# Channel-major residual without transposes in a hybrid decoder trunk, second group in three tiles of 368 columns

## The chip, the cores and the metric

The kernel runs on the 8 NeuronCores of one Trainium2 chip, one launch. Each core takes one of the 8 prompts and 16 of the 128 decoding sequences, with no traffic between cores. The metric is device time in microseconds of the slowest core, as the median of several executions.

## The reference

One layer, then a final norm. A core has T = 2128 positions (16 meta tokens, 2048 prompt tokens, 64 decoding tokens) of 1024 channels:

```
x = x + 0.5 * (silu(rmsnorm(x, g1) @ w1g) * (rmsnorm(x, g1) @ w1u)) @ w1d         # d_ff 2816
z = rmsnorm(x, gm) @ w_in + b_in                                                  # 1536 wide
c = silu(layernorm(depthwise_causal_conv31(z[:, :512] * sigmoid(z[:, 512:1024]))))
q = (trailing means over 2/4/8/16 positions of z[:, 1024:] - z[:, 1024:]) @ w_pool * scale
x = x + concat(c, q) @ w_out + b_out
x = x + 0.5 * (silu(rmsnorm(x, g2) @ w2g) * (rmsnorm(x, g2) @ w2u)) @ w2d
y = rmsnorm(x, gf)                                                                # meta tokens dropped
```

The last 30 inputs of the convolution and the last 15 of the pooling are outputs too.

## The kernel before

The positions are cut into two groups: G = 0 with 1024 columns in tiles of 512 and 512, G = 1 with 1104 columns in tiles of 368, 368 and 368 (`TILES`). Weights are loaded by POOL with a cast to bf16 into a ring of 11 buffers (`cast_load`). The order of all work is written out by hand, once for each engine, and the engines meet by semaphores.

**Token-major parts.** The residual x is kept with positions on the partitions, in 17 blocks of 128 positions (the last has 80), each of 1024 channels in f32 in one of six staging buffers; between stages it lies in DRAM as `xr`. A down projection (`down`, L540) and the output projection (`out`, L582) have 128 positions of the activations as the standing operand and 512 columns of weights as the moving one; a block needs two such halves, of 22 matmuls in `down` and 8 in `out`. VectorE adds each half from PSUM to the staging buffer (`residual`, L974). When both halves are in, ScalarE's `deviation` stores the block and takes the sum of squares with the accumulator of an activation (L738), then Ln (L740) and Exp (L742) of one number per position. VectorE multiplies with that and with the gain (`normalise`, L964; for the last norm `finish`, L1207).

**Channel-major parts.** Gate, up and input projections (`unit`, L502 and L507) want channels on the partitions: weights stand, and 512 or 368 columns of `xT` move. So TensorE transposes every normalised block in 8 pieces (`transpose`, L594) and ScalarE copies them from PSUM to `xT` (`evacuate`, L771). There are 51 such blocks, 17 for each of three norms. Convolution taps (L1008), LayerNorm passes (`ln_scale` L1101, `ln_shift` L1107), and pooling sums run on VectorE with channels on the partitions.

**Order.** A stage of TensorE: feed-forward 1 of G = 0 (gate and up, then down), of G = 1, with the input projection of G = 0 between; input projection of G = 1; output projection of G = 0; feed-forward 2 gate and up of G = 0; its down, beside which the LayerNorm of G = 1 runs (`ln_second`, `beside_second`); output projection of G = 1; gate and up of G = 1; its down; end. In a down stage and in an output stage two PSUM buffers `psd` alternate: a matmul group waits in `free_d` for the residual of the group before the last. LayerNorm steps on ScalarE are `ln_copies`, `ln_mean`, `ln_std` (an Ln and an Exp) and `ln_out` (four silus, L820); Ln and Exp share a table of functions, silu needs another, and each change is an ACT_TABLE_LOAD.

SP loads the blocks of x in the order of use, as staging buffers come free, and POOL adds the output bias to `xr` in DRAM (`add_bias`). ScalarE issues the stores of `xr`. The last block of all is finished in two halves (`first_half`, `last_block`, `last_half`).

Of the kernel before, what the change touches and what calls it, by code (L numbers as in the profile page):

```python
# [6 lines left out]
F32 = mybir.dt.float32  # L7
# [4 lines left out]
D = 1024  # L12
# [23 lines left out]
BLOCKS = (tuple(range(0, 8)), tuple(range(8, 17)))  # L36
NB = 17

C_BIN, C_BDW, C_LNG, C_LNB, C_PSC, C_WDW = 0, 12, 16, 20, 24, 28
NCONST = C_WDW + CONV_W * 4  # L40
# [5 lines left out]
NSTG = 6  # L46
NBO = 4
NXN = 3
# [6 lines left out]
LN_AT = (4, 3)  # L55
# [17 lines left out]
def rows_of(b):  # L73
    return min(128, T - b * 128)


def group_of(b):
    return 0 if b < 8 else 1


def local(b):
    return b * 128 - COL0[group_of(b)]


def segments(b):

    out = []
    c = b * 128
    end = c + rows_of(b)
    while c < end:  # L90
        if c < NMETA:
            e = min(end, NMETA)
            out.append(("meta", c, c - b * 128, e - c))
        elif c < PT:
            e = min(end, PT)
            out.append(("p", c - NMETA, c - b * 128, e - c))
        else:
            e = end
            out.append(("s", c - PT, c - b * 128, e - c))
        c = e  # L100
    return out


def blocks_in(G, t):

    c, n = TILES[G][t]
    return [b for b in BLOCKS[G] if local(b) < c + n and local(b) + rows_of(b) > c]


def halves(G):  # L110

    b0, b1 = BLOCKS[G][-2:]
    return [(b, i) for b in BLOCKS[G][:-2] for i in range(2)] + [(b0, 0), (b1, 0), (b0, 1), (b1, 1)]

# [28 lines left out]
def down_seq(f, G):  # L143
    return [("d", f, b, i) for b, i in halves(G)]
# [11 lines left out]
def q_seq(G):  # L156
    return [("q", G, t, g) for t in range(len(TILES[G])) for g in range(4)]


DSEQ_PE = (down_seq(0, 0) + cv_seq(0) + q_seq(0) + down_seq(0, 1) + cv_seq(1) + [("o", b, h) for b in BLOCKS[0] for h in range(2)]  # L160
           + q_seq(1) + down_seq(1, 0) + [("o", b, h) for b in BLOCKS[1] for h in range(2)] + down_seq(1, 1))
# [25 lines left out]
def sg_users():

# [1326 lines left out]
```

## Time and profile before

| | us |
|---|---|
| median of the runs | 1175.55 |
| lowest run | 1175.27 |
| the profiled execution | 1175.59 |
| its span, from the first to the last instruction, on the slowest core | 1174.0 |
| spans of all cores | 1170.1 to 1174.0 |

The span is what the rows below cut up; the profiled execution lasted 1.6 longer. The granted clock of TensorE was 0.993 to 0.998 on the eight cores. A row of the timeline has its start and duration in us, then engine, line, operation, output and inputs and the count of instructions merged; in brackets the idle time before it and what ended that.

### The profile page before, as it was taken

Reading aid. Unit: us, or ns where it says so; the run is one execution under the profiler, and the core shown is the slowest. Engines: PE = TensorE matmul, PEld = TensorE weight load, DVE = VectorE, ACT = ScalarE, POOL = GpSimd, SP = SyncE. Lnnn points to the kernel's source line nnn. Section 1 sums busy time; section 2 is a strip of 40 time slices with the busy share of each in tenths; the row PEclk is TensorE's granted clock in tenths of the full one; section 3 lists DMA queues with packets and bytes.
Section 4 is the critical chain, followed back from the end, with each engine's and each line's share of the span. In section 5 each row is a group of like instructions: output and inputs, shape, how many; then the busy total and the mean of one; then the engine's idle time right before and its main releaser. Section 6 shows DMA issues by size and latency. Waiting matters only on the chain.

```text
span 1174.0 us, 18745 instructions; the slowest of 8 cores (1170.1 to 1174.0 us)
## 1 busy us (share of the span) xinstructions
PE 1151.2 (98%) x6356; PEld 606.1 (52%) x6356; DVE 658.3 (56%) x769; ACT 409.2 (35%) x747; POOL 98.0 (8%) x176
## 2 busy tenths in 40 slices
PE   5999999999999999999999999999999999999997
PEld 4444444445566666444655444444444666666443
DVE  3133223542999999835377889999466322222222
ACT  6268511224313211243665313211476411111212
POOL 1100000010111110000100111111000100000000
PEclk8999999999999999999999999999999999999999
DMA  8999943259856564323996998666348994444231
GB/s 204 192 214 200 212 84 76 108 125 202 140 108 109 108 106 71 84 105 96 197 158 200 219 138 126 108 119 124 114 113 284 214 159 73 72 73 69 78 90 51
DMA packets 44474, 156.26 MB, mean 133 GB/s; under 512 B 5760, under 2 KB 6912, under 8 KB 44352
## 3 DMA queue, kind: packets, MB, share of 16 engines
q0 software_dynamic: 24848, 89.63, 46.6%
q1 hardware_dynamic: 13200, 43.55, 12.2%
q10 hardware_dynamic: 6336, 21.87, 4.8%
q8 instruction: 57, 0.93, 0.3%
q14 instruction: 33, 0.27, 0.1%
HBM read 209.50 MB, written 36.37 MB: 209 GB/s over the span
## 4 chain that ended last, share of the span: by engine, by line
PE 96%; DMA 2%; ACT 1%; issue 1%; SPq 0%; DVE 0%; ACTq 0%; DVEq 0%; POOLq 0%
PE psg L502 30%; PE psu L507 30%; PE psd L540 28%; PE psd L582 5%; PE pst L594 2%; DMA sb_stg<-xp 1%; DMA sb_w<-wgu 1%; ACT sb_xa L820 0%; PE psd L602 0%; PE psu L614 0%; PE psg L613 0%; PE psd L559 0%; ACT sb_xa L771 0%; DVE sb_stg L974 0%; SPq L1350 0%
## 5 line engine op out<-in xcount | busy, mean ns | idle before, releaser
L540 PE MATMUL psd<-sb_w,sb_h 128*128 128x512 bf16 (+1 forms) x1496 | 326.1, 379 | 0.0
L957 DVE TENSOR_TENSOR sb_h<-psu,sb_sg 128x368 bf16<-128x368 f32 (+1 forms) x220 | 131.7, 599 | 244.1 <-PE psu L507 226.6
L703 ACT ACTIVATE sb_sg<-psg 128x368 f32<-128x368 f32 (+1 forms) x220 | 115.6, 525 | 412.0 <-PE psg L502 389.1
L540 PEld LDWEIGHTS psd<-sb_w,sb_h 128*128 128x128 bf16 (+1 forms) x1496 | 147.6, 99 | 171.7
L502 PE MATMUL psg<-sb_xb,sb_w 128*128 128x368 bf16 x1200 | 211.5, 319 | 0.3 <-ACT sb_sg L712 0.3
L507 PE MATMUL psu<-sb_xb,sb_w 128*128 128x368 bf16 x1200 | 211.5, 319 | 0.0
L502 PE MATMUL psg<-sb_xa,sb_w 128*128 128x512 bf16 x800 | 190.3, 381 | 5.4 <-ACT sb_xa L771 3.0
L507 PE MATMUL psu<-sb_xa,sb_w 128*128 128x512 bf16 x800 | 189.4, 380 | 0.0
L738 ACT ACTIVATE sb_xn<-sb_stg 128x1024 bf16<-128x1024 f32 (+1 forms) x67 | 70.7, 1055 | 237.9 <-DVE sb_stg L974 231.6
L507 PEld LDWEIGHTS psu<-sb_xb,sb_w 128*128 128x128 bf16 x1200 | 117.4, 98 | 69.6
L502 PEld LDWEIGHTS psg<-sb_xb,sb_w 128*128 128x128 bf16 x1200 | 117.1, 98 | 70.3 <-issue 0.7
L974 DVE SCALAR_TENSOR_TENSOR sb_stg<-psd,sb_stg 128x512 f32<-128x512 f32 (+1 forms) x102 | 70.2, 690 | 139.5 <-PE psd L540 119.9
L1008 DVE SCALAR_TENSOR_TENSOR sb_xa<-sb_u,sb_consts,sb_xa 128x1024 f32<-128x1024 bf16 x104 | 129.1, 1277 | 0.0
L502 PEld LDWEIGHTS psg<-sb_xa,sb_w 128*128 128x128 bf16 x800 | 77.8, 98 | 96.4 <-issue 7.0
L507 PEld LDWEIGHTS psu<-sb_xa,sb_w 128*128 128x128 bf16 x800 | 78.5, 98 | 95.0 <-issue 1.1
L1008 DVE SCALAR_TENSOR_TENSOR sb_xb<-sb_u,sb_consts,sb_xb 128x1040 f32<-128x1040 bf16 x96 | 119.8, 1294 | 0.0
L1289 POOL DMA_DIRECT2D sb_w<-wgu x88 | 47.0, 541 | 600.4 <-PE psu L507 364.4
L964 DVE SCALAR_TENSOR_TENSOR sb_xn<-sb_stg,sb_rs,sb_gb 128x1024 bf16<-128x1024 f32 (+1 forms) x51 | 65.3, 1282 | 54.9 <-ACT sb_rs L742 52.1
L1289 POOL DMA_DIRECT2D sb_w<-wd x44 | 23.5, 534 | 289.8 <-PE psu L507 282.3
L1207 DVE SCALAR_TENSOR_TENSOR sb_stg<-sb_stg,sb_rs,sb_gb 128x1024 f32<-128x1024 f32 x16 | 20.5, 1284 | 29.3 <-ACT sb_rs L742 29.3
L594 PE MATMUL pst<-sb_ident,sb_xn 128*128 128x128 bf16 (+1 forms) x392 | 30.1, 221 | 6.6 <-DVE sb_xn L964 6.4
L594 PEld LDWEIGHTS pst<-sb_ident,sb_xn 128*128 128x128 bf16 (+1 forms) x392 | 26.0, 100 | 17.0 <-issue 7.3
(117 smaller groups left out, 565.1 us busy)
## 6 DMA issues: line engine op xcount, KB each, us to landing
sb_w<-wgu POOLq DMA_DIRECT2D x88, 512.0 KB, 14.9
sb_w<-wd POOLq DMA_DIRECT2D x44, 512.0 KB, 5.2
xr<-sb_stg ACTq DMA_DIRECT2D x32, 512.0 KB, 4.4
sb_stg<-xr SPq DMA_DIRECT2D x32, 512.0 KB, 5.3
sb_stg<-xp SPq DMA_DIRECT2D x30, 512.0 KB, 10.2
xr<-bout POOLq DMA_DIRECT2D x16, 512.0 KB, 8.8
sb_w<-win POOLq DMA_DIRECT2D x12, 512.0 KB, 16.9
yp<-sb_stg SPq DMA_DIRECT2D x8, 512.0 KB, 2.6
```

Of the source, the lines that this page charges most:

```text
L502: ins = e.matmul(psg[pair][:, 0:N], lhsT=gu_w(n, 0, kc), rhs=xT[G][:, kc, c0:c0 + N], start=(kc == 0), stop=(kc == KC - 1))
L507: ins = e.matmul(psu[pair][:, 0:N], lhsT=gu_w(n, 1, kc), rhs=xT[G][:, kc, c0:c0 + N], start=(kc == 0), stop=(kc == KC - 1))
L540: ins = e.matmul(psd[DNO[x] % 2][0:rows, :], lhsT=h[:, j, c0:c0 + rows], rhs=flat_w(n0, flat), start=(j == 0), stop=(j == JC - 1))
L582: ins = e.matmul(psd[DNO[x] % 2][0:rows, :], lhsT=lhs, rhs=w, start=(k == 0), stop=(k == KC - 1))
L594: ins = e.transpose(out=pst_of(v)[:, kc, 0:rows], in_=xn_t[n % NXN][0:rows, kc * 128:(kc + 1) * 128], identity=ident[0:rows, 0:rows])
L703: e.activation(out=dst[:, 0:N], in_=psg[UNIT_NO[u] % 2][:, 0:N], func=AF.Silu).then_inc(a_g.s, 1)
L738: e.activation(out=junk[0:rows, :], in_=stage(v)[0:rows, :], func=AF.Square, accum_out=ss[0:rows, n:n + 1]).then_inc(a_ss.s, 1)
L957: e.tensor_tensor(out=h[:, j, c0:c0 + N], in0=psu[UNIT_NO[u] % 2][:, 0:N], in1=sg_t[k][:, 0:N], op=ALU.mult).then_inc(v_un.s, 1)
L964: e.scalar_tensor_tensor(out=xn_t[XNO[v] % NXN][0:rows, :], in0=stage(v)[0:rows, :], scalar=rs[0:rows, n:n + 1], in1=gain[0:rows, :], op0= ...
L974: e.scalar_tensor_tensor(out=part, in0=psd[DNO[x] % 2][0:rows, :], scalar=scale, in1=part, op0=ALU.mult, op1=ALU.add).then_inc(v_x.s, 1)
L1008: ins = e.scalar_tensor_tensor(out=acc, in0=ubuf[:, c, k:k + Np], scalar=cc(C_WDW + c * CONV_W + k), in1=was, op0=ALU.mult, op1=ALU.add)
L1289: e.dma_start(out=ring[n % NW][:, :], in_=w_src(n), max_dma_last_dim=8192).then_inc(d_w[n % NW].s, 16)
```

## The change

The residual is kept with channels on the partitions everywhere. It is cut into chunks: one tile of columns by one block d of 128 channels, 512 or 368 columns in f32, in 15 buffers (`NX`). x comes in and y goes out in that layout (the host turns the arrays), `xr` too.

- In `down` and `out` a block of 128 by 128 weights stands and the tile's columns of `h`, or of the convolution and pooling results, move: 22 or 8 matmuls a chunk, 16 chunks for G = 0, 24 for G = 1 (also in the last stage, by `LAST_TILES`).
- Transposes and their copies fall away. The sum of squares runs across partitions: ScalarE squares each chunk to bf16 (`square`), VectorE adds squares of up to four chunks (`add_square`), and TensorE multiplies these sums with a matrix of ones (`norm_stats`, 3 or 4 matmuls a tile), which leaves the result on all partitions. ScalarE takes Ln and Exp of the whole tile (`root`), and VectorE writes `xT` directly, chunk by chunk, with the gain per partition (`normalise`), for the last norm in place.
- The bias is added in `residual`, gains and bias are columns of the constants; POOL's `add_bias` and its wait for the end of the second group's output stage go.
- Normalising and storing of a tile are spread beside the next tile's chunks. LayerNorm steps of G = 1 move to later chunks: `ln_shift(1, 2)`, `root` of the last `d2` tile of G = 0 and `ln_out(1, 2)` now stand in the output stage of G = 1.

In the diff the functions of TensorE come first, then those of ScalarE, VectorE and SP; `down_phase` and `out_phase` exist on each of the three.

```diff
+LAST_TILES = ((0, 368), (368, 368), (736, 368))
...
-LN_AT = (4, 3)
+LN_AT = ({11: 0, 14: 1}, {9: 0, 11: 1, 13: 2})
...
+def sums_of(kind, G, t):
...
+    if kind == "d1" or (kind, G) == ("d2", 1):
+        return ((0, 1, 2, 3), (4, 5, 6), (7,))
+    return ((0, 1), (2, 3), (4, 5, 6), (7,))
...
+            def norm_stats(v, g0=0, g1=KC):
...
+                for g in range(g0, min(g1, len(sums))):
+                    ch = (*v, sums[g][-1])
+                    if begins_sum(ch):
+                        e.wait_ge(a_sq.s, a_sq.at(ch))
+                    else:
+                        e.wait_ge(v_add.s, v_add.at(ch))
+                    e.matmul(bank[:, 0:n], lhsT=ones_ln[:, :], rhs=acc_of(ch)[:, 0:n], start=(g == 0), stop=(g == len(sums) - 1)).then_inc(pe_s.s, 1)
...
-                    ins = e.matmul(psd[DNO[x] % 2][0:rows, :], lhsT=h[:, j, c0:c0 + rows], rhs=flat_w(n0, flat), start=(j == 0), stop=(j == JC - 1))
+                    ins = e.matmul(psd[DNO[x] % 2][:, 0:N], lhsT=flat_w(n0, flat), rhs=h[:, j, c0:c0 + N], start=(j == 0), stop=(j == JC - 1))
...
+                for n, (_, _, t, d) in enumerate(chunks(f"d{f + 1}", G)):
+                    down(f, G, t, d)
+                    if t and d == 0:
+                        norm_stats((f"d{f + 1}", G, t - 1))
+                    if g is not None and n in LN_AT[g]:
+                        ln_stats(g, LN_AT[g][n])
+
+            def out_phase(G):
+                for _, _, t, d in chunks("out", G):
+                    out(G, t, d)
+                    if t and d == 1:
+                        norm_stats(("out", G, t - 1))
+                    if G == 1 and t == 0 and d == 0:
+                        norm_stats(("d2", 0, 1))
...
+            def square(ch):
...
+                e.activation(out=square_of(ch), in_=xs(ch), func=AF.Square).then_inc(a_sq.s, 1)
+                if ch[0] in ("d1", "out"):
+                    store(e, ch)
+
+            def root(v):
...
+                e.wait_ge(pe_s.s, pe_s.at((v, len(sums_of(*v)) - 1)))
...
+                e.activation(out=rr[:, 0:n], in_=pss[VNO[v] % 2][:, 0:n], func=AF.Ln, scale=CC / D, bias=epsc[:, 0:1]).then_inc(a_lg.s, 1)
                 e.wait_ge(a_lg.s, a_lg.at(v))
+                e.activation(out=rr[:, 0:n], in_=rr[:, 0:n], func=AF.Exp, scale=-0.5).then_inc(a_rs.s, 1)
...
+            def ln_second(n):
...
+                elif n == 12:
                     ln_std(1, 1)
                     ln_out(1, 0)
+                elif n == 13:
                     ln_mean(1, 2)
+                elif n == 14:
                     ln_std(1, 2)
                     ln_out(1, 1)
...
+            def out_phase(G):
+                for ch in chunks("out", G):
+                    _, _, t, d = ch
+                    square(ch)
+                    if t and d == 1:
+                        root(("out", G, t - 1))
+                    if G == 1 and t == 0:
+                        if d == 0:
+                            root(("d2", 0, 1))
+                            ln_out(1, 2)
+                        if 2 <= d < 6:
+                            for i in (2 * d - 4, 2 * d - 3):
+                                store_y(e, ("d2", 0, 1, i))
...
+            def add_square(ch):
+
+                if begins_sum(ch):
+                    return
+                n = cols(ch)[1]
+                e.wait_ge(a_sq.s, a_sq.at(ch))
...
+                e.tensor_tensor(out=x, in0=x, in1=square_of(ch), op=ALU.add).then_inc(v_add.s, 1)
...
             def beside_second(n):
...
+                elif n == 14:
                     ln_shift(1, 1)
                     ln_var(1, 2)
+                elif n == 15:
                     ln_prod(1, 2)
                     ln_scale(1, 2)
...
             def out_phase(G):
+                seq = chunks("out", G)
+                for n, ch in enumerate(seq):
+                    _, _, t, d = ch
+                    if n:
+                        add_square(seq[n - 1])
+                    residual(ch, ("o", G, t, d))
+                    if t and 2 <= d < 6:
+                        normalise(("out", G, t - 1, 2 * d - 4))
+                        normalise(("out", G, t - 1, 2 * d - 3))
+                    if G == 0 and n % 4 == 1:
                         conv(1)
+                    if G == 1 and t == 0:
+                        if d == 0:
+                            ln_shift(1, 2)
+                        if 1 <= d < 5:
+                            normalise(("d2", 0, 1, 2 * d - 2))
+                            normalise(("d2", 0, 1, 2 * d - 1))
+                add_square(seq[-1])
...
+            def load(ch):
+                n = CNO[ch]
+                if n >= NX:
+                    was = CHUNKS[n - NX]
+                    e.wait_ge(v_xn.s, v_xn.at(was))
+                    if stored(was):
+                        e.wait_ge(*store_landed(was))
```

## Rows read from the trace of the kernel before

**Rows 1.** The page: busy time of the engines, chain that ended last.
```profile
PE 1151.2 (98%) x6356; PEld 606.1 (52%) x6356; DVE 658.3 (56%) x769; ACT 409.2 (35%) x747; POOL 98.0 (8%) x176
...
PE 96%; DMA 2%; ACT 1%; issue 1%; SPq 0%; DVE 0%; ACTq 0%; DVEq 0%; POOLq 0%
```

**Rows 2.** Timeline of PE: second group's last up half, first down blocks.
```profile
471.41 1.41 PE L507 MATMUL psu<-sb_xb,sb_w 128*128 128x368 bf16 x8
472.66 19.16 PE L540 MATMUL psd<-sb_w,sb_h 128*128 128x512 bf16 x88
491.65 0.61 PE L594 MATMUL pst<-sb_ident,sb_xn 128*128 128x128 bf16 x8
492.10 8.15 PE L540 MATMUL psd<-sb_w,sb_h 128*128 128x512 bf16 x37
```

**Rows 3.** Timeline of PE: second group's output projection, next gate unit.
```profile
880.27 1.03 PE L582 MATMUL psd<-sb_xa,sb_xb 128*128 128x512 bf16 x4
...
888.60 1.02 PE L582 MATMUL psd<-sb_xa,sb_xb 128*128 128x512 bf16 x4 [1.25 <-DVE sb_stg L974]
...
916.22 1.41 PE L502 MATMUL psg<-sb_xb,sb_w 128*128 128x368 bf16 x8
```

**Rows 4.** Groups of VectorE by shape: count, busy us, mean ns, idle before.
```profile
L974 DVE SCALAR_TENSOR_TENSOR sb_stg<-psd,sb_stg 128x512 f32<-128x512 f32 x96 | 66.1, 690 | 129.1 <-PE psd L540 110.9 <-PE psd L582 18.1
...
L957 DVE TENSOR_TENSOR sb_h<-psu,sb_sg 128x368 bf16<-128x368 f32 x132 | 71.1, 539 | 132.5 <-PE psu L507 129.6 <-ACT sb_sg L703 2.0 <-DVE sb_xa L1008 0.2
...
L1101 DVE TENSOR_TENSOR sb_xb<-sb_xb,sb_sg 128x1472 f32<-128x1472 f32 x3 | 5.1, 1693 | 0.3
...
L1001 DVE TENSOR_SCALAR sb_xa<-sb_u,sb_consts 128x1024 f32<-128x1024 bf16 x2 | 1.5, 806 | 0.0
...
L1008 DVE SCALAR_TENSOR_TENSOR sb_xb<-sb_u,sb_consts,sb_xb 128x1040 f32<-128x1040 bf16 x96 | 119.8, 1294 | 0.0
```

**Rows 5.** Groups of ScalarE by line and shape.
```profile
L796 ACT ACTIVATE sb_csq<-sb_xb 128x368 bf16<-128x368 f32 x6 | 3.0, 497 | 0.0
...
L809 ACT ACTIVATE sb_sg<-sb_sg 128x512 f32<-128x512 f32 x2 | 1.2, 618 | 0.0
...
L820 ACT ACTIVATE sb_xb<-sb_xb,sb_consts 128x368 bf16<-128x368 f32 x12 | 7.3, 682 | 0.0
```

**Rows 6.** Timeline of ScalarE: a store, a table load, and their successors.
```profile
560.55 0.33 ACTq L460 DMA_DIRECT2D xr<-sb_stg  x1
560.98 1.06 ACT L738 ACTIVATE sb_xn<-sb_stg 128x1024 bf16<-128x1024 f32 x1 [10.71 <-DVE sb_stg L974]
...
864.38 1.28 ACT L740 ACT_TABLE_LOAD   x1
865.68 0.29 ACT L740 ACTIVATE sb_sd<-sb_ss,sb_epsc 128x1 f32<-128x1 f32 x1
```

**Rows 7.** DMA issues: engine, count, KB each, median us to landing.
```profile
sb_stg<-xr SPq DMA_DIRECT2D x32, 512.0 KB, 5.3
...
yp<-sb_stg ACTq DMA_DIRECT2D x7, 512.0 KB, 2.8
```

**Rows 8.** Timeline, the last matmuls.
```profile
1154.69 12.47 PE L540 MATMUL psd<-sb_w,sb_h 128*80 128x512 bf16 x57
```

**Rows 9.** Timeline of all engines, the start.
```profile
14.37 1.06 ACT L738 ACTIVATE sb_xn<-sb_stg 128x1024 bf16<-128x1024 f32 x1
...
19.78 0.53 POOL L1289 DMA_DIRECT2D sb_w<-wgu  x1 [8.79 <-DMA sb_stg<-xp]
...
20.11 1.89 PE L502 MATMUL psg<-sb_xa,sb_w 128*128 128x512 bf16 x8 [1.07 <-ACT sb_xa L771]
...
28.34 3.18 PE L502 MATMUL psg<-sb_xa,sb_w 128*128 128x512 bf16 x8 [2.42 <-DMA sb_w<-wgu]
...
39.93 1.89 PE L502 MATMUL psg<-sb_xa,sb_w 128*128 128x512 bf16 x8
```

**Rows 10.** Windows: busy us by engine, granted clock, DMA share, GB/s.
```profile
12.00:20.00 8.00, 6.10 (x56) 5.48 (x56) 4.19 (x4) 7.03 (x13) 0.22 (x1) 0.59 1.03 262
```

More of the change, by code:

```diff
@@ L70, in total, with tiles_of, chunks, sum_of @@
         return len(self.value) * self.step
[L73 to L113, printed above, removed]
+def tiles_of(kind, G):
+    return LAST_TILES if (kind, G) == ("d2", 1) else TILES[G]
+def chunks(kind, G):
+    return [(kind, G, t, d) for t in range(len(tiles_of(kind, G))) for d in range(KC)]
+def sums_of(kind, G, t):
+    if (kind, G, t) == ("n1", 0, 0):
+        return tuple((d,) for d in range(KC))
+    if kind == "n1" and G == 1:
+        return ((0, 1, 2, 3), (4, 5, 6, 7))
+    if kind == "d1" or (kind, G) == ("d2", 1):
+        return ((0, 1, 2, 3), (4, 5, 6), (7,))
+    return ((0, 1), (2, 3), (4, 5, 6), (7,))
+def sum_of(ch):
+    return [g for g, ds in enumerate(sums_of(*ch[:3])) if ch[3] in ds][0]
+def begins_sum(ch):
+    return ch[3] == sums_of(*ch[:3])[sum_of(ch)][0]
 def gu_order(f, G):
@@ L143, in down_seq, with out_seq @@
 def down_seq(f, G):
-    return [("d", f, b, i) for b, i in halves(G)]
+    return [("d", f, G, t, d) for _, _, t, d in chunks(f"d{f + 1}", G)]
+def out_seq(G):
+    return [("o", G, t, d) for _, _, t, d in chunks("out", G)]
 def ln_group(f, G):
@@ L501, in unit @@
                 for kc in range(KC):
+                    if j == 0:
+                        e.wait_ge(v_xn.s, v_xn.at(("d1" if kind == "z" else norm_kind(kind), G, t, kc)))
                     ins = e.matmul(psg[pair][:, 0:N], lhsT=gu_w(n, 0, kc), rhs=xT[G][:, kc, c0:c0 + N], start=(kc == 0), stop=(kc == KC - 1))
                 ins.then_inc(pe_g.s, 1)
+                if between:
+                    norm_stats(between)
                 if free_u:
@@ L618, in down_phase @@
                 g = ln_group(f, G)
-                done = []
-                for b, half in halves(G):
-                    down(f, b, half)
-                    if half == 0:
-                        continue
-                    done.append(b)
-                    if f == 0 and len(done) >= 2 and b < BLOCKS[G][-1]:
-                        transpose(("d1", done[-2]))
-                    t = len(done) - 1 - LN_AT[g] if g is not None else -1
-                    if g is not None and 0 <= t < len(TILES[g]):
-                        ln_stats(g, t)
+                for n, (_, _, t, d) in enumerate(chunks(f"d{f + 1}", G)):
[11 more added lines that the diff above has]
+                        norm_stats(("d2", 0, 1))
             def warm(count):
@@ L1247, in _ @@
             pending["conv"] = [x for x in conv_order if x[0] == 1]
-            for _, _, c, t in z_units(1):
+            for n, (_, _, c, t) in enumerate(z_units(1)):
+                if n == 1:
+                    for d in range(KC):
+                        normalise(("d1", 1, 2, d))
                 if c < 4:
@@ L1261, in _ @@
             for i, (j, t) in enumerate(gu_order(1, 0)):
+                if i in (0, 1, 2):
+                    for d in range(3 * i, min(KC, 3 * i + 3)):
+                        normalise(("out", 0, 1, d))
                 hidden(1, 0, j, t)
+                if i < 2:
+                    continue
                 if i in (2, 5, 8, 11):
```

734 lines of the change are left out of this document (295 added, 439 removed).

## Prediction

> **What bounds the kernel now.** I read the page first: TensorE is busy for 1151.2 of 1174.0 us, and the chain of waits lies on it for 96% [rows 1]. So whatever leaves its instruction stream leaves the time, unless a new wait fills the hole. Its pace comes from the timeline, from start to start, since the mean durations of the groups overlap: 88 matmuls of 512 columns in 18.99 us are 0.216 each, eight of 368 columns in 1.25 us are 0.156 each, and the eight transposes of a block take 0.45 [rows 2]. Next I looked for the stage where the other engines have least time for each matmul: the second group's output projection, where a residual step follows every eight matmuls. It runs from 880.27 to 916.22, 35.95 us [rows 3]; its 144 matmuls at 0.216 and 7 transposed blocks at 0.45 are 34.25, so only 1.7 us of it are waits, 1.25 of them in one piece. The change keeps this stage and rebuilds all that stands around it, and that decides my forecast.
>
> **TensorE's stream.** The down projections go from 1496 matmuls of 512 columns (323.1 us at the pace of [rows 2]) to 704 of 512 and 1056 of 368 columns (152.1 + 164.7 = 316.8): -6.3. The output projection goes from 272 of 512 (58.8) to 128 of 512 and 192 of 368 (57.6): -1.2. Of the 51 transposed blocks 8 belong to the start; the other 43, three of them short ones of 80 rows, are about -18.9. The sums of squares are new on TensorE, as matmuls with the matrix of ones: outside start and end 22 of 512 and 33 of 368 columns, +9.9. Together **-16.5**. If nothing else moved, this alone would be 1159 us.
>
> **The second group's output stage.** What is new here is that every residual on VectorE stands behind add_square of the chunk before it, which waits for ScalarE's square, which stands behind whatever ScalarE has queued. Durations: a 512-column residual 0.69, a 368-column VectorE pass 0.54, a LayerNorm pass over four chunks 1.69 [rows 4]; a 368-column square 0.50, an Ln or Exp of 512 columns 0.62, four 368-column silus 2.4 (7.3 us for 12) [rows 5]; a table load 1.28, a store issued on ScalarE 0.43 to the next instruction [rows 6]. VectorE steps one behind another overlap by some 0.08. The trace has no add of two bf16 tiles; at 368 columns I bound it between 0.29 (the one-source pass, 806 ns for 1024) and 0.54 [rows 4] and take 0.35, as operand and result are half as wide as those of the 0.54 row. Handing over from engine to engine is 0.1.
>
> Let S be the end of the first group's last down chunk, 15; chunk 14 ends 4.75 (22 x 0.216) earlier. VectorE then does a residual, ln_shift(1,1) and ln_var(1,2) and is done at S-1.85. ScalarE has run a silu just before, so ln_std(1,2) loads a table, then Ln and Exp: S+0.65. ln_out(1,1) follows with another load and four silus: S+4.4. Only then can it square chunk 15: S+5.0. TensorE has done its first output chunk by S+1.25 and stands at norm_stats for that square until S+5.1: **3.8 us lost**. ScalarE goes on with a square and a store (S+6.0), root(d2,0,1) with a load, Ln and Exp (S+8.7), ln_out(1,2) with a load and four silus (S+12.5), and only now the square of output chunk 1 (S+13.0). VectorE sits in add_square for that square, the residual of chunk 2 behind it (S+14.0); TensorE has done chunks 1 to 3 by S+9.2 and needs this residual for its buffer: **4.8 more**. From there VectorE paces the tile, with two 512-column passes of the final norm besides add and residual, until chunk 7. Its load follows a store: CHUNKS[n-15] is the chunk (d2,0,1,0), issued about S+15.6, landed 2.8 later, then 5.3 for the load [rows 7], about S+24. TensorE's ninth chunk ends at S+25.7, where 10 chunks at 1.25 and four sums would give S+13.3: 12.4 lost. In the second tile root comes 3.5 us after the tile before it is summed (load, Ln, Exp), and normalise, add and residual need 1.4 to 1.9 a chunk against 1.25: 2.6 lost; in the third tile, with no load, 0.6; at the end TensorE waits 1.4 for the last square. **+17.0**, and the 1.7 of today's waits go. Both ends: +8 if ScalarE loads its tables while it waits and the adds cost 0.29; +22 if adds cost 0.54 and loads land at twice 5.3.
>
> The Trainium skill (ScalarE: Activation LUTs, What ACT_TABLE_LOAD costs) puts a switch of tables at 1.28 us and 1.38 of drain on top. Here the load's successor starts 1.30 after the load [rows 6], so the drain isn't seen; with it the four loads of this chain would make 5.5 us more, 1190 in all.
>
> **First group's output stage and the other seams.** A chunk is 1.73 here. In the second tile VectorE has two passes of 0.6, residual, add and, at every fourth chunk, a convolution tap of 1.29 [rows 4], 2.3 to 3.6 a chunk: 1.0 us lost after what the double buffer takes up, and 2.2 at the seam to the next gate stage, where norm_stats stands between its first two halves and waits for the last square. **+3.2** (0 to 6: a row for either end is lacking, so I double or drop it). At the other two seams residual and square (1.3 to 1.5) outlast the first eight matmuls (1.25): **+0.4**.
>
> **The end.** Now the last matmul is issued so that TensorE ends at 1167.2 [rows 8], 6.8 before the span does. Then: residual 0.6, square 0.5, the last sum 0.3, Ln and Exp 1.1, eight normalise steps 3.8, with handing over 6.6, then a store of 2.8 [rows 7]: 9.6, **+2.8** (2 to 4).
>
> **The start.** Block 3 of x has landed by 14.37, the first gate matmul begins at 20.11, the second weight is issued at 19.78 and ends a wait at 28.34, the third unit is done at 39.93 [rows 9]. After: the same 2 MB of the first tile without the gain's 0.5 MB, landed at about 12.5; square, sum, Ln, Exp, normalise 3.4; eight normalise steps of 0.6 pace the first eight matmuls; the second weight still follows x, at about 25. The second tile's root stands behind a silu on ScalarE and pays a load, and its first unit is done near 42: **+2** (-3 to +6).
>
> **The clock.** After TensorE had stood for over 5 us at the start, its granted clock was 0.59 from 12 to 20 us [rows 10], near the lower of its two levels (1.2 and 2.4 GHz); after 2.4 us of standing at 28.34 eight matmuls took 3.18 [rows 9] instead of 1.89; after the 1.25 us in today's output stage they kept pace [rows 3]. Two stands of 4 to 5 us are what I expect above, so I add **+1.5**, about one such stretch (0 up to the rival below).
>
> **Costed at nothing.** The bias additions and gain loads fall away; no wait of the chain stood on them. Loads of x move the same bytes in 160 pieces of at most 256 KB; SP queues them in order behind v_xn and store_landed, 15 chunks ahead, which covers 6 chunks (20 us) in the down stages; without cover each costs one landing, 5.3. In the first feed-forward's second group a down chunk is 3.43 and VectorE has two taps, an add and a residual, 3.2: without cover 7 chunks pay some 0.3. Weights are taken in over a whole tile instead of two half blocks and POOL's wait for the output stage goes, so gate weights come earlier; no weight wait follows the start today.
>
> **Sum:** -16.5 - 1.7 + 17.0 + 3.2 + 0.4 + 2.8 + 2.0 + 1.5 = +8.7. The profiled execution took 1175.59, 1.6 beyond its span, and is the median within 0.04: **1184 us**, 0.7% slower, which measurement hardly tells from no change (its bound is about 2%).
>
> **Rivals.** *The stream decides:* ScalarE clears its LayerNorm work before S, and the output stages lose 5 us at most in place of 20.2. For it: TensorE waits nearly nowhere today, though ScalarE already does silus and loads around 880. Against it: the order of ln_std, ln_out, square and root is fixed by the queue. 1184 - 15 - 1.5 = 1167; 0.27.
> *The clock falls in the second group's output stage* and stays low (the other side). 24 chunks of 2.49 and the sums at double, 4, are 64 us instead of 47.7, and one slow stretch of 1.3 follows in the gate stage: 1184 + 17.5 - 1.5 = 1200, slower than the bound. For: stands of 4 to 5 us are in between those after which rows 9 and 10 show slow matmuls. Against: between stands TensorE works at its full pace, and the rest is denser. It decides from a granted clock under 0.55 in that stage. 0.15. The Trainium skill (TensorE: Matmul & The Clock Gate, HAM oscillation) tells of kernels that fall back to the low clock at every wait for data; [rows 10] agree with a fall after standing.
> *The pace is not the gate stage's:* with weights standing and h moving the down matmuls run at more than 0.156 and 0.216; at 3% more, 9.5 us, 1194. Against: gate and up already run so. 0.05.
>
> **How the numbers follow.** The forecast has 0.53, with its own range of 1173 to 1195 from the ends +8 to +22, start and adds. The range of 1164 to 1198 takes in the first rival and stops short of most of the second, leaving some 0.15 outside. Faster by over 2% (below 1152) needs more than the whole stream gain: 0.03. Slower by over 2% (above 1199): most of the clock rival and some of the long landings: 0.12. Within: 0.85.
>
> **What will show it.** TensorE's pace of 0.156 and 0.216 in the down stages and no transposes. In the second group's output stage about 49 us from its first matmul to the next gate stage, one wait of TensorE on ScalarE's square of 3 to 4 us and one on VectorE's residual of 4 to 5, with two table loads and four silus on ScalarE between them. A tail of about 9.6 after the last down matmul. I am wrong if the stage takes under 40 us (the stream decides), if its clock is under 0.9, or if a down stage shows waits of over 5 us.

## The result and the profile after

The changed kernel takes 1201.92 us (median of 4 runs, 1201.18 to 1204.11) against 1175.41 for the kernel before on the same chip: a ratio of **1.0231 [1.0211, 1.0251]**, slower by 26.5 us. The prediction was 1184, with a range of 1164 to 1198. In one call, that of e13 to e16, four cores ran slower with every kernel and the kernel before took 1183.78 us, so runs are set against each other by their ratio to the kernel before in the same call. The page of the changed kernel, busy time and the chain of waits [rows 1]:

```profile
PE 1147.2 (96%) x6330; PEld 617.6 (51%) x6330; DVE 695.2 (58%) x965; ACT 346.6 (29%) x611; POOL 82.5 (7%) x159
...
PE 87%; ACT 3%; DMA 3%; DVE 3%; issue 2%; ACTq 0%; SPq 0%; DVEq 0%; POOLq 0%
```

TensorE has 4 us less to do than before, but the chain that ended last lies on it for 87% instead of 96%: memory, VectorE and ScalarE took the rest. What TensorE waited for on the slowest core (total us, times, longest):

```profile
PE psd L565 <- DVE sb_xc L912: 17.7, 14, 5.6
PE psg L472 <- DVE sb_xa L904: 8.1, 2, 4.3
PE pss L498 <- ACT sb_acc L697: 7.7, 7, 3.1
PE psg L472 <- DMA sb_w<-wgu: 4.4, 1, 4.4
```

L565 is the output projection, L472 the gate matmuls, L498 the sums of squares; L912 is the residual step, L904 normalise, L697 square.

The stages, from TensorE's timeline of each of the eight cores, as the median of eight. A stage runs from its first matmul to that of the next.

| stage | before | after | |
|---|---|---|---|
| to the first down stage | 183.9 | 190.1 | +6.2 |
| down(0,0) to down(0,1) | 287.3 | 285.2 | -2.1 |
| down(0,1) to out(0) | 142.9 | 138.0 | -4.8 |
| out(0) | 30.3 | 30.7 | +0.4 |
| gate stage of the first group, second feed-forward | 154.7 | 156.9 | +2.2 |
| down(1,0) | 79.7 | 81.8 | +2.1 |
| **out(1)**, the second group's output stage | 35.95 | 52.3 | **+16.3** |
| last gate stage | 165.3 | 166.4 | +1.1 |
| down(1,1) | 85.6 | 83.4 | -2.3 |
| behind the last down matmul | 6.9 | 10.0 | +3.1 |

That is 22 us by the medians of the stages; the median core as a whole ends 23 us later (1195.7 against 1172.5). The rest is the spread of the cores: a run lasts as long as its slowest core, which was 1.5 us above the median core before (1174.0) and is 4.1 now:

```profile
core 1: 1188.0 us, clock 0.987
core 2: 1188.2 us, clock 0.988
...
core 5: 1199.9 us, clock 0.985
```

Only two stages differ from core to core: the start (the first down stage begins at 185.2 to 192.0) and out(1), 49.2 to 57.2 us, where it was 35.9 to 36.0 on every core before. All others agree within half a microsecond.

**The output stage out(1)** on core 5, TensorE's timeline (start, duration, matmuls, and in brackets the wait ahead and its releaser), for [rows 3]:

```profile
882.92 0.79 PE L565 MATMUL psd<-sb_xb,sb_xa 128*128 128x368 bf16 x4
...
888.09 0.38 PE L498 MATMUL pss<-sb_acc,sb_ones_ln 128*128 128x512 bf16 x1 [3.12 <-ACT sb_acc L697]
888.31 0.78 PE L565 MATMUL psd<-sb_xb,sb_xa 128*128 128x368 bf16 x4
...
896.59 1.28 PE L565 MATMUL psd<-sb_xb,sb_xa 128*128 128x368 bf16 x4 [4.38 <-DVE sb_xc L912]
897.66 1.43 PE L565 MATMUL psd<-sb_q,sb_xa 128*128 128x368 bf16 x4
...
913.48 1.38 PE L565 MATMUL psd<-sb_xb,sb_xa 128*128 128x368 bf16 x4 [5.58 <-DVE sb_xc L912]
914.66 1.43 PE L565 MATMUL psd<-sb_q,sb_xa 128*128 128x368 bf16 x4
...
940.15 1.41 PE L472 MATMUL psg<-sb_xb,sb_w 128*128 128x368 bf16 x8
```

The forecast waits are there: 3.12 on the square (3.8 forecast), 4.38 on the residual behind add_square (4.8), and a longer one in front of chunk 7's residual. Behind the two long waits four matmuls take 1.28 to 1.43 instead of 0.78; behind the 3.12 they don't. The chain of waits shows what chunk 7 stood for (start, us):

```profile
897.02 7.22 DMA y<-sb_xc
904.35 8.22 DMA sb_xc<-xr
912.73 0.61 DVE sb_xc L912
```

A store and a load, 15.4 us together, where the prediction had taken 2.8 + 5.3 from [rows 7]. The landings of the whole stretch from 883 to 920 (count, KB, median us to landing) say why:

```profile
y<-sb_xc ACTq DMA_DIRECT2D x8, 256.0 KB, 7.7
sb_xc<-xr SPq DMA_DIRECT2D x11, 184.0 KB, 7.2
xr<-sb_xc ACTq DMA_DIRECT2D x11, 184.0 KB, 6.6
sb_w<-wgu POOLq DMA_DIRECT2D x1, 512.0 KB, 17.9
```

And GpSimd's timeline: eleven weight loads of the last gate stage go out one by one from 843 on, where the kernel before let go three here and held the others until its output stage was ending (below, the hold).

```profile
843.23 0.53 POOL L1246 DMA_DIRECT2D sb_w<-wgu  x1 [38.79 <-PE psd L526]
...
880.17 0.53 POOL L1246 DMA_DIRECT2D sb_w<-wgu  x1 [2.93 <-PE psd L526]
883.62 0.53 POOL L1246 DMA_DIRECT2D sb_w<-wgu  x1 [2.92 <-PE psd L526]
```

In the windows of core 5 the DMA engines are full (share 1.00) from 883.6 to 896.6 and move 204 GB/s.

**The start**, TensorE's timeline of core 5, for [rows 9]:

```profile
17.91 3.57 PE L472 MATMUL psg<-sb_xa,sb_w 128*128 128x512 bf16 x8 [4.28 <-DVE sb_xa L904]
...
28.36 3.57 PE L472 MATMUL psg<-sb_xa,sb_w 128*128 128x512 bf16 x8 [4.38 <-DMA sb_w<-wgu]
...
40.03 5.22 PE L472 MATMUL psg<-sb_xa,sb_w 128*128 128x512 bf16 x8 [3.84 <-DVE sb_xa L904]
45.05 2.76 PE L479 MATMUL psu<-sb_xa,sb_w 128*128 128x512 bf16 x8
```

The third unit is done at 47.65 (39.93 before); on the median core at 47.7, where it was 38.4. The last squares of its tile stand on ScalarE behind the silu of the second unit, and that unit behind the second weight. The row +6.2 of the table holds a gain too: the second group's nine transposed blocks are gone from this stage.

### The profile page after: what moved, and what is told of

Read it like the earlier page. It is cut to its first block, busy times and chain, and to the rows that moved or that the text cites. A ratio compares the mean times of both kernels' runs of the same rounds, so it can differ in the third digit from the quotient of the medians.

```text
span 1199.9 us, 18888 instructions; the slowest of 8 cores (1188.0 to 1199.9 us)
## 1 busy us (share of the span) xinstructions
PE 1147.2 (96%) x6330; PEld 617.6 (51%) x6330; DVE 695.2 (58%) x965; ACT 346.6 (29%) x611; POOL 82.5 (7%) x159
## 4 chain that ended last, share of the span: by engine, by line
PE 87%; ACT 3%; DMA 3%; DVE 3%; issue 2%; ACTq 0%; SPq 0%; DVEq 0%; POOLq 0%
PE psg L472 30%; PE psu L479 30%; PE psd L526 24%; PE psd L565 2%; DMA sb_xc<-x 1%; DVE sb_xc L912 1%; DMA sb_w<-wgu 1%; DMA sb_xc<-xr 1%; DVE sb_xb L904 1%; PE pss L498 1%; DMA y<-sb_xc 1%; ACT L707 1%; ACT sb_rr L707 0%; ACT sb_xa L758 0%; DVE sb_xa L904 0%
## 5 line engine op out<-in xcount | busy, mean ns | idle before, releaser
L526 PE MATMUL psd<-sb_h,sb_w 128*128 128x368 bf16 (+1 forms) x1760 | 319.3, 343 | 0.4 <-DVE sb_xc L914 0.3
L526 PEld LDWEIGHTS psd<-sb_h,sb_w 128*128 128x128 bf16 x1760 | 172.1, 98 | 145.0 <-issue 1.1
L472 PE MATMUL psg<-sb_xb,sb_w 128*128 128x368 bf16 x1200 | 211.5, 319 | 0.3 <-ACT sb_sg L672 0.3
L472 PE MATMUL psg<-sb_xa,sb_w 128*128 128x512 bf16 x800 | 195.1, 386 | 13.0 <-DVE sb_xa L904 8.1
L472 PEld LDWEIGHTS psg<-sb_xb,sb_w 128*128 128x128 bf16 x1200 | 117.3, 98 | 70.9 <-issue 0.9
L472 PEld LDWEIGHTS psg<-sb_xa,sb_w 128*128 128x128 bf16 x800 | 78.9, 99 | 111.1 <-issue 20.7
L914 DVE SCALAR_TENSOR_TENSOR sb_xc<-psd,sb_xc 128x368 f32<-128x368 f32 (+1 forms) x80 | 48.1, 601 | 135.2 <-PE psd L526 135.1
L697 ACT ACTIVATE sb_sq<-sb_xc 128x368 bf16<-128x368 f32 (+1 forms) x90 | 49.3, 548 | 160.2 <-DVE sb_xc L914 135.9
L697 ACT ACTIVATE sb_acc<-sb_xc 128x368 bf16<-128x368 f32 (+1 forms) x70 | 39.6, 566 | 137.4 <-DVE sb_xc L914 94.2
L926 DVE TENSOR_TENSOR sb_acc<-sb_acc,sb_sq 128x368 bf16<-128x368 bf16 (+1 forms) x90 | 33.3, 370 | 30.9 <-ACT sb_sq L697 30.9
L904 DVE SCALAR_TENSOR_TENSOR sb_xb<-sb_xc,sb_consts,sb_rr 128x368 bf16<-128x368 f32 x72 | 40.4, 594 | 5.9 <-ACT sb_rr L709 5.9
L904 DVE SCALAR_TENSOR_TENSOR sb_xa<-sb_xc,sb_consts,sb_rr 128x512 bf16<-128x512 f32 x48 | 33.0, 745 | 18.0 <-ACT sb_rr L709 18.0
```

The lines of the kernel that those rows point to most:

```text
L472: ins = e.matmul(psg[pair][:, 0:N], lhsT=gu_w(n, 0, kc), rhs=xT[G][:, kc, c0:c0 + N], start=(kc == 0), stop=(kc == KC - 1))
L526: ins = e.matmul(psd[DNO[x] % 2][:, 0:N], lhsT=flat_w(n0, flat), rhs=h[:, j, c0:c0 + N], start=(j == 0), stop=(j == JC - 1))
L697: e.activation(out=square_of(ch), in_=xs(ch), func=AF.Square).then_inc(a_sq.s, 1)
L904: e.scalar_tensor_tensor(out=dst, in0=xs(ch), scalar=cc(gain + d), in1=rr[:, 0:N], op0=ALU.mult, op1=ALU.mult).then_inc(v_xn.s, 1)
L914: e.scalar_tensor_tensor(out=xs(ch), in0=psd[DNO[x] % 2][:, 0:N], scalar=0.5, in1=xs(ch), op0=ALU.mult, op1=ALU.add).then_inc(v_x.s, 1)
L926: e.tensor_tensor(out=x, in0=x, in1=square_of(ch), op=ALU.add).then_inc(v_add.s, 1)
```

## The experiments

All ratios are to the kernel before, run beside each kernel. "Stage" is out(1) in the profiled execution, on the median core, with the range over the cores.

| run | ratio [95%] | stage, us |
|---|---|---|
| changed kernel | 1.0231 [1.0211, 1.0251] | 52.3 (49.2 to 57.2) |
| e1 residual first | 1.0182 [1.0167, 1.0197] | 52.6 (51.0 to 55.9) |
| e2 two buffers | 1.0210 [1.0194, 1.0225] | 53.5 (50.2 to 55.2) |
| e3 weights later | 1.0238 [1.0221, 1.0255] | 50.2 (48.7 to 52.2) |
| e4 start order | 1.0169 [1.0154, 1.0184] | 53.7 (49.6 to 55.6) |
| e5 ScalarE's order | 1.0239 [1.0224, 1.0254] | 55.9 (54.3 to 58.1) |
| e6 eight buffers | 1.0222 [1.0202, 1.0243] | 49.9 (48.2 to 56.2) |
| e7 = e5 + e6 | 1.0217 [1.0202, 1.0232] | 52.2 (48.3 to 55.9) |
| e8 = e7 + e1 + e4 | 1.0165 [1.0148, 1.0182] | 49.9 (46.9 to 54.8) |
| e9 weights last | 1.0177 [1.0161, 1.0193] | 49.75 (47.6 to 50.9) |
| e10 = e9 + e5 | 1.0132 [1.0116, 1.0148] | 44.45 (42.6 to 44.8) |
| e11 = e10 + e1 + e4 | 1.0046 [1.0028, 1.0064] | 43.9 (43.4 to 44.8) |
| e12 = e11 + tail | 1.0050 [1.0030, 1.0070] | 44.1 (42.5 to 47.0) |
| e13 before, no hold | 1.0135 [1.0109, 1.0161] | 47.7 (47.4 to 51.0) |
| e14 = e12 + e6 | 0.9987 [0.9968, 1.0006] | 40.7 (40.6 to 41.6) |
| e15 = e14, silu last | 0.9990 [0.9975, 1.0006] | 40.9 (40.6 to 42.3) |
| e16 = e15, GpSimd norm | 1.0115 [1.0089, 1.0141] | 54.6 (54.5 to 54.8) |
| e17 = e14, more rounds | 1.0015 [1.0006, 1.0024] | 40.7 (40.6 to 41.7) |

**e1.** In VectorE's down_phase and out_phase:

```diff
-                    if n:
-                        add_square(seq[n - 1])
                     residual(ch, ("o", G, t, d))
+                    if n:
+                        add_square(seq[n - 1])
```

> VectorE does each residual ahead of the add_square of the chunk before, in the down and the output stages. Theory A (two chains in a row: ScalarE's queue first, then the store and load of chunk 7's buffer): the wait of 4.38 us before the fifth output chunk falls under 1, but the load of chunk 7 lands when it did, so the wait before its residual grows from 5.6 to about 8 or 9 and the time falls by 1 us at most, 1201 to 1202. Rival B (each wait stands for itself): the 4.4 us are gained whole, 1197 to 1198.

Measured: the ratio falls by 0.5% (1197.86 us), Rival B's size, but not at Rival B's place: the stage is as long as it was. The gain lies at the two seams, where an output stage meets the next gate stage and norm_stats waits for the last square: the two gate stages are 1.4 and 1.2 us shorter on the median core. In the stage only the length is Theory A's. The wait of 4.38 does not fall under 1: seven cores have 2.7 to 2.9 us there, one 1.8, and the wait ahead of the square grows from 3.12 to 3.45.

**e2.** `EXTRA = {("out", 1, 0, 7): 0, ("out", 1, 1, 0): 2}` puts these two chunks into sg buffers; their load waits for pe_ln alone.

> Two more chunk buffers at one place alone: the last chunk of the first tile and the first chunk of the second tile of the second group's output stage use sigmoid buffers that are idle there, so their loads need no store before them. Theory A: the wait of 5.58 us before chunk 7's residual goes, and with it the slow matmuls behind it (about 1.9): 1194.5 to 1197, the 4.38 wait stays. Rival B (VectorE's own work paces the stage): other waits on VectorE's residual take its place, under 2 us gained, 1200 or more.

Measured: Theory A missed. The time, 1201.04 us, is Rival B's, and so is the wait that moved on, but not its cause: chunk 7's wait went, and TensorE stood for 1.8 to 5 us two chunks later, at the chunk whose buffer now needed the same store.

**e3.** In GpSimd's program, ahead of the last cast_load:

```diff
+            cast_until(("wd", 1, 0, 2))
+            e.wait_ge(pe_d.s, pe_d.at(out_seq(1)[-8]))
             cast_load(len(WEIGHTS))
```

> GpSimd's weight loads of the last gate stage, but for the first three, wait until the third tile of the second group's output stage begins. Rival C (the weight loads slow the store and the load of chunk 7 from 8.1 to 15.4 us): the two landings together come to 8 to 10 us, 5 us or more gained, 1195 to 1197. Theory A gives the weights a small share, since many chunk stores and loads run at the same time: 1 to 2 us gained, 1200 to 1201.

Measured: in the stage Rival C wins: 2 us less on the median core and 5 on the slowest. But the time is no better: let go eight chunks before the end, the weights now hit the loads of the third tile, and the gate stage takes 171.6 us on the median core in place of 166.4. Core 2, TensorE at the seam, and VectorE's wait behind it:

```profile
941.34 0.46 PE L498 MATMUL pss<-sb_acc,sb_ones_ln 128*128 128x368 bf16 x1 [5.78 <-ACT sb_acc L697]
```

```profile
939.94 0.60 DVE L912 SCALAR_TENSOR_TENSOR sb_xc<-psd,sb_consts,sb_xc 128x368 f32<-128x368 f32 x1 [4.84 <-DMA sb_xc<-xr]
```

**e4.** On ScalarE, and alike on VectorE (adds and normalise) and TensorE (norm_stats behind the first unit):

```diff
-                if t == 0 and j < 2:
-                    square(("n1", 0, 1, 4 + 2 * j))
-                    square(("n1", 0, 1, 5 + 2 * j))
-                    if j == 1:
-                        root(("n1", 0, 1))
+                if (j, t) == (0, 0):
+                    for d in range(4, KC):
+                        square(("n1", 0, 1, d))
+                    root(("n1", 0, 1))
```

> At the start squares, sums, root and normalise of the second tile of columns stand ahead of the silu and the product of the second gate unit, so they no longer wait for the second weight. Theory A: the third gate unit begins right behind the second, near 34.3 instead of 40.0, and at a higher clock, done at 38 to 40 instead of 47.65: 6 to 9.5 us gained, 1192.5 to 1196. Rival D (the weights set the pace of the whole start): the next unit waits for its weight instead, under 3 us gained, 1199 or more.

Measured: Theory A. The first down stage begins at 182.8 instead of 190.1 on the median core. TensorE of a slowest core (core 4) has no stand of over 0.3 us left between second and third unit:

```profile
32.69 1.89 PE L479 MATMUL psu<-sb_xa,sb_w 128*128 128x512 bf16 x8
34.41 0.81 PE L472 MATMUL psg<-sb_xa,sb_w 128*128 128x512 bf16 x3
35.51 0.38 PE L472 MATMUL psg<-sb_xa,sb_w 128*128 128x512 bf16 x1 [0.28 <-DVE sb_xa L903]
...
40.10 1.89 PE L472 MATMUL psg<-sb_xa,sb_w 128*128 128x512 bf16 x8
```

**e5.** ScalarE: `ln_out(1, 1)` leaves ln_second, and in out_phase

```diff
                             root(("d2", 0, 1))
-                            ln_out(1, 2)
+                        elif d < 5:
+                            h2 = (0, 1) if d % 2 else (2, 3)
+                            ln_out(1, 1 if d < 3 else 2, h2)
```

> ScalarE alone is reordered around the second group's output stage: square of the last down chunk and root(d2,0,1) come ahead of ln_out(1,1), and the silus of ln_out(1,1) and ln_out(1,2) follow two at a time behind the squares of output chunks 1 to 4, with one table load for all. Theory A: the waits of 3.1 and 4.4 us fall under 1 each; the store that chunk 7's load needs leaves some 4 us earlier, so that its wait stays between 2 and 6; the stage takes 46 to 48 us on the median core instead of 52.3, the time 1195 to 1198. Rival B (VectorE's passes pace the first tile anyway): waits under 1.5 us each before every output chunk, stage over 50, 1200 or more.

Measured: Theory A fell. The two waits went, yet the stage grew by 3.6 us: VectorE, asked earlier, stood for loads that had not landed. Its timeline on core 5:

```profile
896.76 0.60 DVE L913 SCALAR_TENSOR_TENSOR sb_xc<-psd,sb_consts,sb_xc 128x368 f32<-128x368 f32 x1 [2.78 <-DMA sb_xc<-xr]
...
901.76 0.60 DVE L913 SCALAR_TENSOR_TENSOR sb_xc<-psd,sb_consts,sb_xc 128x368 f32<-128x368 f32 x1 [3.08 <-DMA sb_xc<-xr]
...
915.89 0.60 DVE L913 SCALAR_TENSOR_TENSOR sb_xc<-psd,sb_consts,sb_xc 128x368 f32<-128x368 f32 x1 [4.61 <-DMA sb_xc<-xr]
```

So the waits on ScalarE's queue had covered the landings behind them.

**e6, e7, e8.** e6 puts ("out",1,0,7) and ("out",1,1,0 to 6) into idle rows of h (j from 12 on); their loads wait for down(1,0)'s last matmul. e7 adds e5, e8 adds e1 and e4 to that.

> Eight more chunk buffers for the second group's output stage, in rows of h that are idle there, for the last chunk of its first tile and the first seven of its second: none of these loads needs a store before it. With two more buffers the wait only went on to the chunk two places behind, so Theory A asks for all of them: the wait of 1.3 to 5.7 us (by core) before chunk 7's residual goes on every core and none follows it; the stage takes 45 to 48 us, with a spread between cores under 2 us instead of 8; 1192 to 1196. Rival B: waits on VectorE take its place, 50 us or more, 1199 or more.

> The new order on ScalarE and the eight buffers together. Theory A: with both chains gone VectorE's own passes are left (24 adds and residuals of 0.95, eight passes of 0.74 and sixteen of 0.55, one pass of 1.7: 39 us): the stage takes 40 to 43 us on all cores, 1187 to 1190. If only one of the two chains matters, no better than the better of the two alone by more than 2 us.

> The same with the residuals first and the new start order. Theory A, all terms add up: from 1187 to 1190 another 3 at the seams and 6 to 7 at the start, 1177 to 1181, within 0.6% of the kernel before. If the start's gain is eaten by later waits for weights or memory, 1183 or more.

Measured: Theory A missed in all three, and the times are those of the alternatives. The stage falls by 2.4 us with e6 and not at all with e7, and its spread stays near 8 us in each: without the store the loads land late all the same (in e7, from 883 to 920 on the slowest core, a median of 13.9 us into the old buffers and 17.9 into the added ones). What e8 gains are the seams and part of the start, 188.5 us to the first down stage where e4 had 182.8.

**e9.** Theory C in place of A: the hold comes back, until the stage's last load has landed.

```diff
+            cast_until(("wd", 1, 0, 2))
+            e.wait_ge(*x_landed(("out", 1, 2, 7)))
             cast_load(len(WEIGHTS))
```

> GpSimd's weight loads of the last gate stage, but for the first three, wait until the last chunk of x of the second group's output stage has landed (in the run with weights later they were let go eight chunks too early and held up the loads of the third tile). Theory C (these loads, which the change no longer holds back, fill the DMA engines and make each load and store of a chunk 7 to 20 us long): a load of a chunk takes 2 to 6 us in this stage, ScalarE's two waits of 3.1 and 4.4 us stay, the stage takes 46 to 50 us on the median core with a spread under 3, the gate stage behind it stays at 166.4: 1192 to 1196. Rival A (queue and buffers set the stage, memory follows): 51 us or more, 1199 or more.

Measured: Theory C, with a time 0.8 us above its bounds (1196.82); the range of the stage shrinks from 8 us to 3.3, its slowest core is 6.3 faster, the gate stage stays at 166.4. Landings from 883 to 920 on the slowest core:

```profile
xr<-sb_xc ACTq DMA_DIRECT2D x13, 184.0 KB, 4.7
sb_xc<-xr SPq DMA_DIRECT2D x13, 184.0 KB, 4.5
y<-sb_xc ACTq DMA_DIRECT2D x8, 256.0 KB, 5.1
```

The two waits of 3.1 and 4.4 us stand there on every core.

**e10, e11, e12.** e10 is e9 with e5, e11 adds e1 and e4, e12 `LAST_TILES = ((0, 424), (424, 424), (848, 256))`.

> The same with ScalarE reordered. Without the weights' hold that order was 2 us slower than the changed kernel, since loads that had not landed took the place of its waits. Theory C: now the two waits go and nothing takes their place but VectorE's passes: stage 41 to 45 us, 1186 to 1191. If the order itself is bad, no better than the run with the weights last alone.

> Weights last, ScalarE's order, residuals first and the start's order. If the four terms add up: 1186 to 1191 less 3 at the seams and less 6 to 7 at the start, 1177 to 1182.

> The same with the last down stage in tiles of 424, 424 and 256 columns in place of three of 368, so that the passes behind the last matmul are shorter (eight normalise steps of 256 columns in place of 368). The tail falls from 10.0 to about 8.5 us; TensorE's stream is as long, if matmuls of 256 columns keep their pace of 0.11: 1.5 us less than without, 1175.5 to 1180.5. If the weight load of each matmul shows at 256 columns, the down stage grows by some us and nothing is gained.

Measured: e10, just above its bounds, is 5 us better than e9, so the order that gained nothing beside the weights (1.0239 against 1.0231) gains 5 without them. The stage is 55.9 us in e5 and 44.45 here: 11.4 us from the hold alone. What is left are short waits on VectorE's residual, behind which matmuls keep their 0.78; core 4:

```profile
892.55 0.78 PE L565 MATMUL psd<-sb_xb,sb_xa 128*128 128x368 bf16 x4 [0.70 <-DVE sb_xc L913]
894.80 0.78 PE L565 MATMUL psd<-sb_xb,sb_xa 128*128 128x368 bf16 x4 [0.84 <-DVE sb_xc L913]
```

e11 adds up, to 1182.13, the upper end of what was expected. e12's tail is 8.5 us as expected, the last down stage 83.5 as before, but the slowest core's stage was 2 us longer, and the time didn't move.

**e13.** The kernel before, its hold taken out:

```diff
-            cast_until(("wd", 1, 0, 2))
-            e.wait_ge(pe_d.s, pe_d.at(("o", BLOCKS[1][-2], 1)))
             cast_load(len(WEIGHTS))
```

> The kernel before, with one thing of the change alone: GpSimd no longer holds the last gate stage's weight loads back until the second group's output stage ends. Theory C (the hold was what kept the loads of this stage short, in either kernel): loads of x and stores take two to four times as long, the stage of 35.95 us grows by 2 to 8 us on the slowest core and the time by as much: 1178 to 1184. Rival (weight loads hurt only the new layout with its small pieces and its store ahead of a load): no change, 1175 to 1177.

Measured: Theory C, and more than it asked: 1200.60 against 1183.78 us, the stage 47.7 instead of 35.95. From 880 to 925 on core 4 a store of a block takes a median of 17.7 us to land, 5.1 with the hold (core 2 of the kernel before, 880 to 920). TensorE and VectorE of core 4:

```profile
903.92 1.87 PE L582 MATMUL psd<-sb_xa,sb_xb 128*128 128x512 bf16 x4 [5.59 <-DVE sb_stg L974]
```

```profile
903.08 1.29 DVE L974 SCALAR_TENSOR_TENSOR sb_stg<-psd,sb_stg 128x512 f32<-128x512 f32 x2 [7.11 <-DMA sb_stg<-xr]
909.76 1.29 DVE L974 SCALAR_TENSOR_TENSOR sb_stg<-psd,sb_stg 128x512 f32<-128x512 f32 x2 [4.20 <-DMA sb_stg<-xr]
```

So the removed hold costs 12 us of this stage by itself, in the old layout too.

**e14, e15, e16, e17.** e14 is e12 with e6. e15 puts ScalarE's root(n1,0,1) ahead of the first silu. e16 moves the eight final-norm passes to GpSimd, as a tensor_tensor and a tensor_scalar each. e17 is e14 with SP's last waits on the old fifteen buffers alone.

> All edits (weights last, ScalarE's order, residuals first, the start's order, last tiles of 424, 424, 256 columns) and the eight buffers. Left in the stage were waits of 2 to 5 us before chunks 7 and 8. If they are the store and load of one buffer, they go now that the weights no longer fill the DMA engines: stage 40 to 42.5 us with a spread under 2, time 1176 to 1179. If loads issued later only land later, 43 us or more and 1181.

> As the run before it, and at the start ScalarE does the second tile's root ahead of the first silu, which saves two table loads ahead of the second tile's normalise. If that chain sets the third unit, 1 to 1.5 us are gained: 1175 to 1178. If the second weight sets it, nothing.

> As the run before it, and the eight passes of the final norm of the first group's last tile (0.74 us each on VectorE) are done by GpSimd in two passes each. If VectorE's own passes are what is left of the stage, it falls to 36 to 38 us, as in the kernel before, 1171 to 1174. If GpSimd's passes are slow or slow VectorE's down, root(out,1,0) waits for them in turn: 42 us or more, 1178 or more.

> All edits and the eight buffers once more, in more rounds, with the last waits of SP only on the fifteen old buffers' stores (the eight added ones have been waited for by then; their eight waits made the tail 9.3 us instead of 8.5). On the cores of the undisturbed die it ended at 1170 to 1174, as the kernel before does: with the stage at 40.7 and the tail at 8.5, 1172 to 1176, between 0.4% faster and the same. If the stage's loads land late again, 1178 or more.

Measured: with the weights held the eight buffers do what they could not do in e6: the stage is 40.7 us, and alike on all cores. e15 gains nothing in all: its third unit is done at 38.0 us on the median core (39.1 in e14), but a wait near 117 us takes that back, as told below. e16 is its rival, that GpSimd's passes are slow:

```profile
889.17 1.27 POOL L1284 TENSOR_TENSOR sb_xc<-sb_xc,sb_rr 128x512 f32<-128x512 f32 x1 [35.87 <-ACT sb_rr L722]
890.63 1.56 POOL L1286 TENSOR_SCALAR sb_xc<-sb_xc,sb_consts 128x512 f32<-128x512 f32 x1 [0.19 <-POOL sb_xc L1284]
```

The passes take some 24 us for eight chunks. ScalarE, which issues the stores of these chunks, stands for them for 4.1 to 5.3 us ahead of three of the stage's squares (core 2), and the stage grows to 54.6. Whether VectorE's passes are all that is left above 36 us stays open.

e17 missed its 1172 to 1176: 1178.76 us beside 1176.77, in the longest comparison 0.15% behind the kernel before. The stage is 40.7 us as expected and the tail 8.9, but the first down stage begins at 186.4 on the median core. ScalarE and TensorE of core 1, the slowest, show why:

```profile
119.68 0.51 ACT L709 ACTIVATE sb_acc<-sb_xc 128x368 bf16<-128x368 f32 x1 [10.20 <-DMA sb_xc<-x]
```

```profile
120.82 3.57 PE L484 MATMUL psg<-sb_xa,sb_w 128*128 128x512 bf16 x8 [3.40 <-ACT sb_sg L675]
```

A chunk of the second group's x hasn't landed (the DMA engines are full, share 1.02, from 60 to 119.5); its square stands in ScalarE's queue ahead of a silu, and TensorE waits for that. Every run with e4's order has such a wait between 114 and 123 on some cores, a median of 2.9 us in e17 and 4.4 in e8; no run without it has one of over 0.8. So late landings take part of e4's gain back, as they took e5's; what fills the DMA engines there was not tested. No version is measurably faster than the kernel before.

## Why the prediction was wrong, step by step

**The step that failed** stands under "Costed at nothing": "POOL's wait for the output stage goes, so gate weights come earlier". The prediction read it for what it gives the gate stage and not for what it takes from the stage it had protected. It sizes every landing in that stage: the chain through chunk 7's store and load was priced at 8.1 us from rows taken with the hold in place and measured 15.4. With the hold back (e9) the stage is 49.75 us on the median core: the 49 of the forecast. Without it it is 52.3, and 57.2 on the slowest core. By itself the hold is worth 12 us in the kernel before (e13) and 11.4 with ScalarE in order (e5 against e10); in the changed kernel 2.5 on the median core and 6.3 on the slowest, as ScalarE's waits run beside it. The time falls to 1196.8 with it, so it is some 5 us of the 18 that were missing.

**The start** was mis-sized, and by more: +2 was forecast, and the third unit is done 9.3 us later on the median core. (The stage's +6.2 has the nine transposed blocks in it, which the forecast counts under TensorE's stream.) The queue order was named (root behind a silu on ScalarE), but the silu waits for the second weight, landed at 28.36 and not near 25, and the units behind the stands begin at a granted clock of 0.50 (core 5, 28.4 to 31.7 and 40.0 to 45.0). e4 takes 7.3 us off it.

**The spread of the cores** wasn't a term: 2.6 us. The forecast is of one core; the result is the worst of eight, in two stages that hang on memory. Most of it overlaps with the hold: in e9 the slowest core is 1.1 us above the median core.

**The first group's output stage** has waits of 1.7 us on core 5 where 1.0 was forecast, and no experiment took it apart. **The seams** were sized about right: behind out(0) TensorE stands for 1.9 us on core 5 (2.2 forecast), behind out(1) for 0.85 (1.4), at the other two not at all (0.4). e1 shows that VectorE's order alone takes 2.6 of that back.

**The clock** was +1.5. On core 5 the granted clock is 0.52 from 896.6 to 899.7 and 0.50 from 913.5 to 917.0, near the lower of its two levels (1.2 and 2.4 GHz), behind the stands of 4.38 and 5.58 us; the matmuls and sums there take some 3.3 us too long. From 883 to 896 and from 917 to 940 it is 1.00. So the clock rival's price, 1200, came out, but by luck and not by its mechanism. The Trainium skill (TensorE: Matmul & The Clock Gate, HAM oscillation) tells of a kernel that falls back to the low clock at each wait for the next tile's data; here the trace agrees for the waits of 4.38 and 5.58 us, and shows full pace behind the 3.12. The length of a wait alone doesn't settle it: behind 3.45 us in e1 (core 0) the granted clock is 0.52, and behind 2.19 us in e17 (core 5, 118.05 to 121.4) 0.51.

**Right:** TensorE's pace (198 matmuls of 512 columns in 42.73 us, 0.216, and 198 of 368 in 30.86, 0.156), which refutes the pace rival; both ScalarE waits, in place and within 0.7 us; the tail, +3.1 for +2.8; no wait of over 0.4 us in a down stage. The stream rival is refuted with the stage at 52.

The table load needs no drain here either: ScalarE's load at 883.68 is followed by a silu at 884.98, 1.30 later, as in [rows 6], and begins 0.02 behind the Exp before it. The Trainium skill (ScalarE: Activation LUTs, What ACT_TABLE_LOAD costs) has a drain of 1.38 us on top; the measurement decides.

## What to carry to other kernels

A wait that holds a prefetch back has a price of its own: before taking it out, ask which transfers run in the stretch that it kept free, and price their landings anew. The duration of a transfer belongs to the traffic beside it and not to the transfer alone, and when a stage hangs on landings the slowest of eight cores decides. A reorder that takes a wait away gains only what the next resource in line can deliver: ScalarE's order gained nothing with memory full and 0.45% with it free.

## What the runs showed of the hardware

- The weight loads, which cast from f32 to bf16 on the way, fill the DMA engines at a low rate: share 1.00 at 204 GB/s on core 5 from 883.6 to 896.6, against 0.80 at 254 GB/s in e10 (core 4, 906 to 930.8) with chunks alone. A 184 KB load beside them takes a median of 7 us (the changed kernel) to 18 (e7, where eight are queued at once), without them 4.4 (e10, core 4).
- VectorE adds two bf16 tiles of 368 columns in 0.34 us and of 512 in 0.42 (means of 60 and 30), where a pass on f32 takes 0.54 and 0.69 [rows 4].
- GpSimd needs 1.27 us (two f32 sources) and 1.56 us (one source and a scalar) for 512 columns; VectorE does both multiplications in one pass of 0.74.
- 176 matmuls of 256 columns keep pace: the last down stage takes 83.5 us with them (e12) and 83.4 without.
- A wait of 2.19 us ahead of TensorE was enough to bring the granted clock to 0.51 (e17, core 5), one of 3.12 left it at 1.00 (changed kernel, core 5).
